# GpSimd makes the low halves of 27 weight units, and two projections move in the recurrence

**Trace summary.** One profiled execution on the slowest core, in us unless ns is written; L12 is line 12 of the kernel. 1 busy time (PEld: TensorE's weight loads), 2 busy tenths in 40 slices (PEclk: granted clock), 3 DMA queues, 4 the chain that ended last, 5 costly groups with the idle time before them and its releaser, 6 DMA issues.

```text
span 1884.9 us, 25707 instructions
## 1 busy us (share of the span) xinstructions
PE 1810.1 (96%) x9880; PEld 1553.3 (82%) x9880; DVE 1477.6 (78%) x1493; ACT 1229.2 (65%) x1274; POOL 25.0 (1%) x25
## 2 busy tenths in 40 slices
PE   7988999999999999999899999999999999999998
PEld 7777899887789988877688888888888888888886
DVE  7975788566657755765888988889989889898886
ACT  6966655456654444653677777777777777777775
POOL 0000000000000000000000000000000000000000
PEclk9999999999889999999899999999999999999999
DMA  9422455542234554434499999999999999999994
GB/s 365 152 100 90 147 188 180 196 166 108 90 112 180 179 190 163 161 112 146 183 378 365 390 380 343 380 367 394 370 341 388 376 376 366 344 391 376 376 373 167
DMA packets 69235, 492.49 MB, mean 261 GB/s; under 512 B 7808, under 2 KB 8192, under 8 KB 10240
## 3 DMA queue, kind: packets, MB, share of 16 engines
q1 hardware_dynamic: 67248, 484.33, 67.4%
q0 software_dynamic: 1872, 6.55, 1.6%
HBM read 485.61 MB, written 5.24 MB: 260 GB/s over the span
## 4 chain that ended last, share of the span: by engine, by line
PE 83%; DVE 7%; ACT 6%; issue 2%; DMA 0%; POOL 0%; SPq 0%; DVEq 0%; ACTq 0%; POOLq 0%
PE ps L424 26%; PE ps L433 20%; PE ps L426 20%; PE ps L428 6%; PE ps L435 6%; DVE wl L2179 2%; ACT wh L1425 2%; PE ps L1346 1%; PE ps L444 1%; PE ps L1247 1%; DVE hTl L2237 1%; DMA raw<-in_units 0%; ACT hTh L1463 0%; PE ps L839 0%; PE ps L840 0%
## 5 line engine op out<-in xcount | busy, mean ns | idle before, releaser
L3143 DVE TENSOR_TENSOR wl<-raw,wh 128x2048 fp32r<-128x2048 f32 x334 | 761.1, 2291 | 90.5 <-ACT wh L2068 89.9
L2068 ACT ACTIVATE wh<-raw 128x2048 fp32r<-128x2048 f32 x333 | 637.9, 1918 | 185.6 <-PE ps L433 185.6
L424 PE MATMUL ps<-wh,hTh 128*128 128x512 f32 (+2 forms) x1128 | 443.7, 394 | 4.8 <-DVE hTl L2510 1.5
L426 PE MATMUL ps<-wh,hTl 128*128 128x512 f32 (+2 forms) x1128 | 435.3, 387 | 0.0
L2179 DVE TENSOR_TENSOR wl<-raw,wh 128x2048 fp32r<-128x2048 f32 x124 | 283.5, 2290 | 123.7 <-ACT wh L1425 123.4
L1425 ACT ACTIVATE wh<-raw 128x2048 fp32r<-128x2048 f32 x125 | 238.6, 1914 | 138.6 <-PE ps L433 70.2
L433 PE MATMUL ps<-wl,hTh 128*128 128x512 f32 (+2 forms) x1128 | 301.3, 386 | 0.0
L424 PE MATMUL ps<-wh,work_r 128*128 128x512 f32 x648 | 255.3, 394 | 0.0
L426 PE MATMUL ps<-wh,work_r 128*128 128x512 f32 x648 | 253.0, 390 | 0.0
L424 PEld LDWEIGHTS ps<-wh,hTh 128*128 128x128 f32 x1128 | 212.5, 188 | 48.1 <-issue 3.5
L426 PEld LDWEIGHTS ps<-wh,hTl 128*128 128x128 f32 x1128 | 212.6, 188 | 40.2
(11 more groups left out here) (432 smaller groups left out, 1512.3 us busy)
## 6 DMA issues: line engine op xcount, KB each, us to landing
raw<-in_units SPq DMA_DIRECT2D x458, 1024.0 KB, 6.8
x<-in_x SPq DMA_DIRECT2D x2, 512.0 KB, 5.8
work<-in_lru_w SPq DMA_DIRECT2D x1, 1024.0 KB, 16.1
xn<-in_mem SPq DMA_DIRECT2D x1, 1024.0 KB, 17.1
out<-x POOLq DMA_DIRECT2D x2, 512.0 KB, 6.8
consts<-in_consts POOLq DMA_DIRECT2D x1, 768.0 KB, 4.7
xn<-in_moe_gain POOLq DMA_DIRECT2D x1, 512.0 KB, 5.8
consts<-in_consts SPq DMA_DIRECT2D x1, 356.0 KB, 12.4
```

The costliest lines, as they stand in the source:

```text
L424: nc.tensor.matmul(out, sh, mh, start=(first and j == 0), stop=False)
L426: nc.tensor.matmul(out, sl, mh, start=False, stop=False)
L2068: A(wh[:, n % SPLIT, :], raw[:, n % RAW, :], ACT.Copy).then_inc(sem("hi_made"), 1)
L3143: V.tensor_tensor(wl[:, n % SPLIT, :], raw[:, n % RAW, :], wh[:, n % SPLIT, :].bitcast(F32), ALU.subtract).then_inc(sem("lo_made"), 1)
```

**Old kernel.**

- median of 3 runs: 1889.08 us (1888.26 to 1891.15)
- the profiled execution: its own time / its span: 1886.81 us / 1884.9 us
- TensorE matmuls, busy: 1810.1 us (96%)
- VectorE, busy: 1477.6 us (78%)
- ScalarE, busy: 1229.2 us (65%)
- GpSimd, busy: 25.0 us (1%), 25 instructions
- granted TensorE clock, mean: 0.984
- chain that ended last: TensorE 83%, VectorE 7%, ScalarE 6%, issue 2%

**Reference program.**

```python
def hybrid_layer(x, mem, ...):
    proj = rms_norm(x, attn_norm) @ w_in
    ...
    mixed = jnp.concatenate([rms_norm(lru_out, ...), rms_norm(mla_out, ...)], axis=-1)
    x = x + mixed @ w_out
    x = x + memory_cross_attention(rms_norm(x, ...), rms_norm(mem, ...), w_mem_q, w_mem_kv, ..., w_mem_o)
    ...
    return x + (jax.nn.silu(g) * u) @ w_down

def second_block(x, ...):
    h = h + dilated_diff_mixer(rms_norm_2(h, ...), attn_w_in, ..., attn_w_out)
    h = h + swiglu(rms_norm_2(h, ...), ffn_w_gate, ffn_w_up, ffn_w_down)
    h = h + hgrn2_mixer(rms_norm_2(h, ...), hgrn_w_in, ..., hgrn_w_out)
    h = h + moe_swiglu(rms_norm_2(h, ...), ...)
```

**Change tried.** GpSimd makes the low halves of units 6 to 13 ahead of its load of the distance table, and those of 14 to 19 and 56 to 68 behind it; `lo_to` on VectorE passes over them. GpSimd makes one when the low half before it and its own high half stand. In the recurrence a transposition of keys goes behind a projection, the first output ahead of the first key-value product, and one more projection ahead of a transposition.

```diff
+    POOL_LOWS = ((UNITS_AT["w_mem_kv"], UNITS_AT["w_up"]), (UNITS_AT["attn_w_in"] + 3, UNITS_AT["ffn_gate_up"]))
+    pool_makes = [n for first, after in POOL_LOWS for n in range(first, after)]
@@ TensorE, the recurrence
         hg_keysT(0, 0)
-        hg_keysT(0, 1)
         pe.wait_ge(*reached("hgrn_in_read", 7))
         hg_feature(8, 0, 2)
+        hg_keysT(0, 1)
+        hg_out_of(0, 0)
         hg_kv(0, 0)
-        hg_out_of(0, 0)
@@
         hg_scores(1, 1)
+        hg_token(13, 1, 1, 1)
         hg_oT(0, 0)
-        hg_token(13, 1, 1, 1)
         hg_oT(0, 1)
@@ GpSimd
+        def lows(first, after):
+
+            for n in pool_makes:
+                if first <= n < after:
+                    pool.wait_ge(sem("lo_made"), n)
+                    pool.wait_ge(sem("hi_made"), n + 1)
+                    G_.tensor_tensor(wl[:, n % SPLIT, :], raw[:, n % RAW, :], wh[:, n % SPLIT, :].bitcast(F32),
+                                     ALU.subtract).then_inc(sem("lo_made"), 1)
+
+        lows(0, UNITS_AT["w_out"] + 2)
         pool.wait_ge(*reached("mla_kv", 4))
         pool.dma_start(consts[:, CONST["dist"]:], consts_d[:, CONST["dist"]:]).then_inc(sem("dist_loaded"), 16)
+        lows(UNITS_AT["w_out"] + 2, N_FIXED)
@@ VectorE, lo_to
             for n in range(made[0], m):
+                if n in pool_makes:
+                    continue
+                if n - 1 in pool_makes:
+                    dve.wait_ge(sem("lo_made"), n)
                 dve.wait_ge(sem("hi_made"), n + 1)
```

**After the run.** Run time went up by 0.69%.

The changed kernel takes 1900.55 us (median of 4, 1899.08 to 1901.81) against 1888.67 us (median of 4) for the kernel before on the same chip: 1.0069 times as long, 95% interval 1.0052 to 1.0086. It is 12 us slower; 1876 us was predicted.

A forecast was written before the change was run, and what follows sets the result against it. The prediction took TensorE to bound the kernel. Its terms, 7 + 4 + 2 + 2 - 2 = 13 us, gave 1889 - 13 = 1876 us, range 1864 to 1888.

The forecast's parts named there:

- GpSimd's reads may slow VectorE's own operations, 2 us back: Where GpSimd makes low halves: its reads may slow VectorE's own operations, counted as a loss of 2 us.
- TensorE bounds the kernel, and what can come back is its idle time: In the two stretches using the 27 units, TensorE's idle time caps the gain at 33.5 us.
- 7 us from the mixer and memory, for low halves off VectorE's chain: Mixer and memory: subtractions leaving VectorE gain 7 us, counting half their chain share because TensorE stands close behind.
- 4 us from the second attention and 2 us from its clock: Second attention: subtractions and waits for high halves leaving VectorE gain 4 us, a better granted clock 2 us.
- The 2.17 us that the prediction read behind ScalarE's copy: Second attention: after 1.81 us of ScalarE's copy, the chain shows 2.17 us before VectorE goes on.
- 2 us from the reordering in the recurrence: Recurrence: putting a projection ahead of each of two waits gains 2 us.
- Both waits, of 2.4 and 2.9 us: Recurrence: two waits of 2.4 and 2.9 us get a projection put ahead of them, counted as 2 us.
- The strongest way to slower, 1897 us, by low halves that come too late for TensorE: If 9 of 27 low halves end 2.3 us later on TensorE's path, 21 us lost; chance of slower 0.09.
- GpSimd's price: One low-half subtraction on GpSimd was put at 4.6 us, twice VectorE's time; no row priced it.

**Why the prediction was wrong.**

**The main cause.** The kernel became 12 us slower because GpSimd's subtractions hold VectorE. While one of them runs (4.6 us), a VectorE instruction that reads two tensors from SBUF does not proceed until the subtraction ends: one of 351 ns was busy for 4.66 us beside a GpSimd subtraction of 4.58 us. In all, VectorE's instructions other than low halves took 1477.6 - 761.1 - 283.5 = 433.0 us before and 1476.9 - 761.2 - 221.9 = 493.8 us after, which gives back 61 us, all that the 27 low halves had taken (761.1 us are the low halves from unit 124 on, the third number the others that VectorE still makes). About 10 of the 61 us fell on `TENSOR_SCALAR` instructions with one tensor from SBUF, a kind that GpSimd's fills held too.

With GpSimd filling the same buffers for longer (three fills of zeros, 5.4 us) but reading nothing, the kernel took 1870.24 us; the subtractions take 1900.55 us. So the hold by GpSimd's reads costs about 30 us. The kernel's 12 us are those 30 less about 6 us that the reordering in the recurrence gave (1881.62 us alone, against 1887.30 us) and about 11 us that the relief of VectorE gives when nothing is read (1870.24 against 1881.62 us); the remaining 1.4 us is the distance between two sets of runs of the kernel before.

The Trainium skill (SBUF - State Buffer, the section on who interferes with whom) states that VectorE and GpSimd share a port pair that is taken for a whole instruction, and that a VectorE instruction with two SBUF inputs contends with a GpSimd instruction that reads SBUF, not with one that only writes. The traces agree that the hold lasts to the end of GpSimd's instruction (the held one of 4.66 us ended 0.15 us after it) and that reads bring it: a product of 1024 numbers a partition took 5.11 us beside a subtraction, and the same one 1.22 us beside a fill (1.21 us before).

**The step that failed: "GpSimd's reads may slow VectorE's own operations, 2 us back".** The mechanism was named and mis-sized fifteenfold: about 30 us were measured. I gave it 2 us with no row behind it. The numbers of before would have given an estimate of the right size. In mixer and memory VectorE was busy 140.3 of 188.0 us; without the 14 low halves (14 x 2.29 us = 32 us) that is 108 us, 58%. If all of it were of the kind that is held, 14 subtractions of 4.6 us, 64 us in all, would hold it for about 0.58 x 64 = 37 us. With GpSimd's low halves in this stage alone, VectorE's other instructions took 1481.5 - 761.1 - 251.7 = 468.7 us against 433.0 us, 36 us more. That the two agree so well is partly luck, as not all of VectorE's work is of that kind: a group with one of its tensors in PSUM stayed at 471 ns (475 ns before).

**TensorE bounds the kernel, and what can come back is its idle time.** Right as a ceiling, but it hid the risk: in mixer and memory a chain of VectorE and ScalarE steps stands so close that more than half of VectorE's holds came out at TensorE: with GpSimd's low halves in this stage alone VectorE was held 36 us and the kernel took 1908.30 us against 1887.30 us, 21 us more. In the changed kernel the stage, from the launch to the high half of unit 20, went from 190.6 to 211.2 us; TensorE's idle time in mixer and memory grew from 21.1 to 32.7 us, and its 1016 matmuls took 9.3 us more at a granted clock of 0.91 instead of 0.97.

**7 us from the mixer and memory, for low halves off VectorE's chain.** Wrong in itself. Even with the subtractions replaced by two fills of zeros, which read nothing, the stage took 192.4 us, not less than before's 190.6 us. The chain ran through the low halves for 15 us, but ScalarE's steps were close behind: VectorE then waited 4.5 us for ScalarE where it had waited 0.1 us before. TensorE's idle time there did not fall (17.3 us before, 16.9 us with fills), and its granted clock fell from 0.97 to 0.93, for a reason that stays open. Halving the chain's share was a guess in place of asking what ends second.

**4 us from the second attention and 2 us from its clock.** Right in direction, both too small, and lost to the hold: the stage took 138.5 us before, 125.1 us with two fills and 137.6 us in the changed kernel. With fills TensorE was idle 7.6 us less and its matmuls took 5.8 us less, at a granted clock of 0.93 instead of 0.90. So VectorE's stops for ScalarE's high half and its own subtraction did stand on the path there. The 2.17 us that the prediction read behind ScalarE's copy are that subtraction.

**2 us from the reordering in the recurrence.** Right, too small: alone it took the kernel from 1887.30 to 1881.62 us, 5.7 us. Both waits, of 2.4 and 2.9 us, went away whole, not in part; the remaining 0.4 us stay open.

**The strongest way to slower, 1897 us, by low halves that come too late for TensorE.** The time came near, the cause was another one. TensorE waited once for GpSimd's low half in mixer and memory, 2.6 us, and not at all in the second attention. Making the low halves later, with three fills (5.4 us) instead of two (3.6 us), took 3 us more.

**GpSimd's price.** The estimate of 4.6 us stood: 4.63 us mean. The Trainium skill (GPSIMD Engine Reference, section 3.1) states 4497 ns for an add of this size; the shortest here was 4516 ns.

**What to carry to other kernels.**

Before moving work to GpSimd, count what it will hold, not what it takes off: its time, if it reads SBUF, times the share of time in which VectorE works on two SBUF tensors. If it must read SBUF, short instructions lose less than long ones: with the same subtraction in four pieces this kernel took 1878.87 us, in one piece 1900.55 us. Even so GpSimd's part was then worth little, as the reordering alone gave 1881.62 us. And a share of the chain is a gain only down to the next chain; ask what that one is for each stage, since the same relief was worth nothing in the mixer and 13 us in the attention.

**What the runs showed of the hardware that I had not expected.**

- The hold covers whole instructions and shows as busy time: a sum of busy time per engine, compared at equal work, finds it (433.0 to 493.8 us); the view of waits, which lists idle time, does not show it as one.
- It goes the other way too. GpSimd's subtraction, 4.52 us at its shortest, took 5.46 us (from 91.76 us) where a VectorE product that the subtraction ahead of it had held got in first and ended at 92.78 us.
- A fill by GpSimd, which reads nothing, still holds some `TENSOR_SCALAR` instructions, and so does a subtraction (one on 8 numbers a partition went from 171 to 3905 ns). With two fills, one on 2 numbers a partition (0.16 us beside its neighbours) was busy 1.86 us, as long as the fill that started with it:

```profile
42.85 0.16 DVE L2395 TENSOR_SCALAR small<-small 128x2 f32<-128x2 f32 x1
42.92 1.86 DVE L2396 TENSOR_SCALAR small<-small 128x2 f32<-128x2 f32 x1
```

```profile
42.92 1.84 POOL L2128 MEMSET wl<- 128x2048 f32 x1 [42.47 <-DVE wl L2198]
```

  In all, fills held VectorE for 8 to 9 us (1424.5 - 761.2 - 221.9 = 441.4 us against 433.0 us).
- Cutting GpSimd's subtraction costs little: 128 x 2048 in one took 4.63 us, in four pieces 5.60 us, so about 0.3 us for each further one, holds by VectorE included. By the shortest of each (4.52 us, and 4 x 1.26 us) it is an estimated 0.2 us.
